# Expert gathers through a ring of eight slots for the first five tiles, ten from the eightieth gather on

## The chip, the cores and the metric

The kernel runs on one core of a Trainium2 chip. The metric is the device time of one launch in microseconds (us), median of several runs. Before the change it is 1595.98 us (three runs, 1595.51 to 1598.66).

## The reference

A two-layer decoder trunk over 272 rows (16 meta tokens ahead of 256 tokens), 1024 features, float32. Layer 0 mixes with sliding-window attention beside latent attention, layer 1 with gated linear attention. Each layer then has a PEER feed-forward part: for each token and each of 8 heads, two top-16 searches over 128 sub-keys give 16 experts out of 16384, and each expert is one row u and one row v:

```python
u = expert_u[idx]                                   # (token, head, 16, 1024)
act = gelu(einsum('thkd,td->thk', u, x))
w = gate * act
out = einsum('thk,thkd->td', w, expert_v[idx])
```

A final RMSNorm follows, and the meta rows are dropped.

## The kernel before

The rows are worked in three blocks: block 0 holds the 16 meta tokens, blocks 1 and 2 hold 128 tokens each. The expert part is cut into 33 tiles (GATHERED). Tile 0 is the 16 meta tokens of layer 0 with their 8 heads spread over 128 partitions; tiles 1 to 8 are block 1, one tile per head, and tiles 9 to 16 block 2 of layer 0; tiles 17 to 24 and 25 to 32 are layer 1. A tile has 16 picks (TOPK), so there are 528 picks, numbered n = 16 g + k for pick k of tile g.

For each pick GpSimd (POOL) issues one indirect DMA, a gather (L647): each of the 128 partitions fetches its own expert's row of u and v, 8 KB, so 1 MB together, into one slot of the ring `uvrow`. RING is 10 slots. Then

- VectorE (DVE) forms the dot product of the u half with the token rows in `xnow` (dot, L1893);
- ScalarE (ACT) takes the gelu (L1438), multiplies by the gate (L1447) and writes a diagonal matrix with the weights (L1457) into one of 8 places `wdiag` (DIAGS);
- TensorE (PE) multiplies that diagonal with the v half, four matmul instructions of 512 columns in the profile for each pick, and sums in PSUM (mix, L1104). In the tiles that carry a mixer, picks 1, 5 and 9 go to VectorE instead (L1900).

The mix (or L1900) is the last use of a slot. The gather of pick n waits for the last use of the pick that had its slot before (wait_second_used), so gather n waits for mix n - 10. The ten semaphores `uv_in` say when a gather has landed. The slot of a pick was chosen so that the first six gathers (FREE_EARLY) fill slots that the attention stage no longer uses; the other slots hold attention buffers, and POOL waits for the end of attention (o_taken) after the sixth gather.

Each engine has its own program, written out by hand in one fixed order. POOL issues the gathers in order of n, and between them does small inverse square roots for the norms (root, L612), for example before gather 8, and in tile 3 between gathers 58 and 59. A tile's gathers also wait for its indices (idx_ready, L1883). VectorE, between its dots of tile i, searches the experts of tile i+1 (choose_keys after dot 1, choose_sums after dot 4, choose_experts after dot 7) and after dot 3 of tile 1 adds the sum of tile 0 to h (add_experts, L1947); PE's first mix of tile 1 waits for that add. TensorE, between the mixes, does the query projections of layer 0 (L1075, in tiles 0, 1 and 4), the attention's output projection of block 2 (L1059, tile 2), transposes (L692) and, in tiles 5, 6 and from 9 on, pieces of the gated linear attention (L703, L1151 and others). SyncE (SP) loads weights of 2 MB into two places `wring` (L571), each as soon as the group two before it was used last.

Of the kernel before, what the change touches and what calls it, by code (L numbers as in the profile page):

```python
# [37 lines left out]
TOPK, N_KEYS, PH = 16, 128, 8  # L38
EXPERTS = N_KEYS * N_KEYS
RING = 10  # L40
DIAGS = 8
FREE_EARLY = 6
SCRATCH = 4096
# [162 lines left out]
def build(nc, io):  # L206
    ctx = ExitStack()
    with ctx:
        def sb(name, shape, dt=F32):
            return ctx.enter_context(nc.sbuf_tensor(name, shape, dt))  # L210

        def sem(name):
            return ctx.enter_context(nc.semaphore(name))
# [3 lines left out]
        top = sb("top", [P, 2, TOPK])  # L217
        arena = sb("arena", [P, RING * 2 * D + DIAGS * P])
        wring = sb("wring", [P, WSLOTS, KC * 512])
# [15 lines left out]
        def part(t, at, *shape):  # L235
            n = int(np.prod(shape))
            ap = t[:, at:at + n]
            if len(shape) == 1:
                return ap
            names = "abcd"[:len(shape)]  # L240
            return ap.rearrange(f"p ({' '.join(names)}) -> p {' '.join(names)}", **dict(zip(names, shape)))

        def const(name):
            at, w = CONST_AT[name]
            return con[:, at:at + w]
# [11 lines left out]
        def take(*shape):  # L257
            nonlocal at
            ap = part(arena, at, *shape)
            at += int(np.prod(shape))  # L260
            return ap
# [24 lines left out]
        v_mla = take(NB, HALF * HD)  # L286
        assert at <= (RING - 1) * 2 * D, at
        uq = part(hn.rearrange("p b d -> p (b d)"), 0, Q_LORA // P, HALF * QD)
# [5 lines left out]
        def acst(name):  # L294
            a, w = CONST_AT[name]
            return acon[:, a - LIVE_CONSTS:a - LIVE_CONSTS + w]
# [3 lines left out]

        uvrow = part(arena, 0, RING, 2 * D)
        wdiag = part(arena, RING * 2 * D, DIAGS, P)
        top_i = sb("top_i", [P, 2, TOPK], U32)
# [11 lines left out]
        idx = sb("idx", [P, 4, TOPK], U32)  # L315
# [87 lines left out]
        og_ready = sem("og_ready")  # L403
        uv_in = [sem(f"uv_in{i}") for i in range(RING)]
        u_used = sem("u_used")
# [38 lines left out]
        def wait_front_emptied(eng, u):  # L444
            eng.wait_ge(front_emptied[FRONT_AT[u] % 2], FRONT_AT[u] // 2 + 1)
# [4 lines left out]
        def col(name, i=0, n=1):  # L450
            a = COLS[name][0] + i
            return cols[:, a:a + n]
# [39 lines left out]
        def mixer_turn(i):  # L492

            for b, first in FIRST.items():
                if 0 <= i - first < len(SCALAR_AT):
                    return b, i - first
            return None, 0

        def by_vector(g):

            return SHARE if mixer_turn(g)[0] and mixer_turn(g)[1] < len(TENSOR_AT) else ()

        def by_tensor(g):
            return [k for k in range(TOPK) if k not in by_vector(g)]
# [6 lines left out]
        def wait_second_used(eng, g, k):  # L511

            if k in by_vector(g):
                eng.wait_ge(v_added, ADDED[g] + by_vector(g).index(k) + 1)
            else:
                eng.wait_ge(v_mixed, MIXED[g] + by_tensor(g).index(k) + 1)

        def slot_of(n):

            return (n + RING - 1) % RING  # L520

        def rows_of(g, k, kind):

            return uvrow[:, slot_of(TOPK * g + k), kind * D:kind * D + D]

        def wait_landed(eng, g, k):

            n = TOPK * g + k
            eng.wait_ge(uv_in[n % RING], 16 * (n // RING + 1))

        block = ctx.enter_context(nc.Block())

# [71 lines left out]
        @block.gpsimd  # L604
        def _(pool):
            n_root = [0]

            def root(ap_in, ap_out, w):

                n_root[0] += 1  # L610
                pool.wait_ge(norm_ms, n_root[0])
                nc.gpsimd.tensor_tensor(ap_out, ap_in, col("neghalf", 0, w), ALU.pow).then_inc(norm_rs, 1)  # L612


            nc.gpsimd.memset(hT[:, :, 0:PAD], 0.0).then_inc(rows_zero, 1)
            pool.wait_ge(cols_in, 32)
            root(small[:, 0:3], small[:, 3:6], 3)
            root(small[:, 6:12], small[:, 12:18], 6)

            def turn_cos(raw, dst):  # L620

                nc.gpsimd.tensor_tensor(dst, raw, acst("cos"), ALU.mult).then_inc(cos_ready, 1)

            def scale_probs(n):

                pool.wait_ge(rden_ready, n + 1)
                for b in (2, 1):
                    a, w = SCORE_AT[b]
                    p = prob[:, n % 6, a:a + w]
                    nc.gpsimd.tensor_scalar(p, p, stat[:, n % 6, 8 + b:9 + b], None, ALU.mult).then_inc(scaled, 1)  # L630

            pool.wait_ge(small_in, SMALL_LOADS * 16)
            wait_front_emptied(pool, ("kr",))
            turn_cos(rope_in[:, 2], kT_rope)
            for i in range(2):
                wait_front_emptied(pool, ("qr", i))
                turn_cos(rope_in[:, i], qT_rope[:, i])
            for n in range(HEADS):
                scale_probs(n)
                if n == 5:  # L640
                    root(small[:, 0:1], small[:, 3:4], 1)
            def gather(g, k):

                n = TOPK * g + k
                if n >= RING:
                    wait_second_used(pool, (n - RING) // TOPK, (n - RING) % TOPK)
                nc.gpsimd.indirect_dma_start(  # L647
                    out=uvrow[:, slot_of(n), :], out_offset=None, in_=io["peer_uv"].rearrange("l e d -> (l e) d"),
                    in_offset=bass.IndirectOffsetOnAxis(ap=idx[:, g % 4, k:k + 1], axis=0)).then_inc(uv_in[n % RING], 16)

            pool.wait_ge(idx_ready, 1)
            for k in range(FREE_EARLY):
                gather(0, k)
            pool.wait_ge(o_taken, PAIRS)

            def small_root(b):
                root(small[:, b:b + 1], small[:, 3 + b:4 + b], 1)

            for i in range(TILES):
                full, turn = mixer_turn(i)  # L660
                pool.wait_ge(idx_ready, i + 1)
                for k in range(0 if i else FREE_EARLY, TOPK):
                    gather(i, k)
                    if k == 7 and i == 0:
                        small_root(1)
                    if k == 10 and i in (3, EARLY, 26):
                        small_root({3: 2, EARLY: 0, 26: 1}[i])
                    if k == 10 and full and turn == 0 or k == 14 and full and turn == 5:
                        small_root(full)
                    if k == 11 and full and turn == 4:  # L670
                        root(gms[:, 0:4], gms[:, 4:8], 4)
            small_root(2)
# [3 lines left out]
        def _(pe):  # L676
# [414 lines left out]
            def mix(g, picks):  # L1091

                layer, b, x = GATHERED[g]
                mine = by_tensor(g)
                for k in picks:
                    if k not in mine:
                        continue
                    first, last_one = x == 0 and k == mine[0], (x == PH - 1 or g == 0) and k == mine[-1]
                    if first:
                        at_least(pe, y_added, (g + PH - 1) // PH)  # L1100
                    wait_landed(pe, g, k)
                    pe.wait_ge(diag_ready, MIXED[g] + mine.index(k) + 1)
                    for i in range(2):
                        last = nc.tensor.matmul(yacc[:, 512 * i:512 * i + 512], wdiag[:, k % DIAGS, :],  # L1104
                                                rows_of(g, k, 1)[:, 512 * i:512 * i + 512], start=first, stop=last_one)
                    last.then_inc(v_mixed, 1)
# [198 lines left out]
        def _(act):  # L1305
# [143 lines left out]
            def diagonal(g, k):  # L1449
# [3 lines left out]
                act.wait_ge(wgt_ready, TOPK * g + k + 1)  # L1453
                before = [n for n in range((TOPK * g + k) % DIAGS, TOPK * g + k, DIAGS) if n % TOPK in by_tensor(n // TOPK)][-1:]
                if before:
                    wait_second_used(act, before[0] // TOPK, before[0] % TOPK)
                nc.scalar.activation(wdiag[:, k % DIAGS, :], ident if g else const("place"), ACT.Copy,  # L1457
                                     scale=wgt[:, g % 2, k:k + 1]).then_inc(diag_ready, 1)
# [679 lines left out]
```

## Time and profile before

| | |
|---|---|
| median of three runs | 1595.98 us (1595.51 to 1598.66) |
| the profiled execution: time, span | 1593.31 us, 1591.5 us |
| granted TensorE clock, mean over the span | 0.943 |
| PE busy | 1351.0 us (85%) |
| DVE busy | 1075.5 us (68%) |
| ACT busy | 652.0 us (41%) |
| POOL busy | 552.9 us (35%) |
| DMA mean rate over the span | 388 GB/s |
| gathers | 528, 553.68 MB, 82.9% of the time of the 16 DMA engines |

The profile is of one execution of the program. The span runs from its first to its last instruction; 1.8 us of the profiled execution's time lie outside it. Busy shares are means over the whole span. From the end of attention on, at about 160 us, the DMA engines are at work in nearly every slice; the page's line of GB/s shows it slice by slice (39.8 us each).

### The profile page before, as it was taken

Reading aid. Unit: us, or ns where it says so; the run is one execution under the profiler, and the core shown is the slowest. Engines: PE = TensorE matmul, PEld = TensorE weight load, DVE = VectorE, ACT = ScalarE, POOL = GpSimd, SP = SyncE. Lnnn points to the kernel's source line nnn. Section 1 sums busy time; section 2 is a strip of 40 time slices with the busy share of each in tenths; the row PEclk is TensorE's granted clock in tenths of the full one; section 3 lists DMA queues with packets and bytes.
Section 4 is the critical chain, followed back from the end, with each engine's and each line's share of the span. In section 5 each row is a group of like instructions: output and inputs, shape, how many; then the busy total and the mean of one; then the engine's idle time right before and its main releaser. Section 6 shows DMA issues by size and latency. Waiting matters only on the chain.

```text
span 1591.5 us, 14945 instructions
## 1 busy us (share of the span) xinstructions
PE 1351.0 (85%) x4114; PEld 646.1 (41%) x4114; DVE 1075.5 (68%) x2615; ACT 652.0 (41%) x1909; POOL 552.9 (35%) x582
## 2 busy tenths in 40 slices
PE   8999989798887598988978589788979687878886
PEld 7755544354333243433444234333435232333332
DVE  2154776777776875768775676867867777767664
ACT  1133444344554445444433436334424444444442
POOL 0035434433433323334243233333333344333331
PEclk9989999999999899999989889999989999999999
DMA  6601999999999999999999999999999999999995
GB/s 253 252 2 62 426 403 424 424 426 426 427 427 426 409 392 362 424 423 424 426 424 422 427 414 419 426 422 419 426 422 428 426 425 413 426 427 426 427 426 240
DMA packets 108104, 617.68 MB, mean 388 GB/s; under 512 B 10956, under 2 KB 11212, under 8 KB 40439
## 3 DMA queue, kind: packets, MB, share of 16 engines
q0 software_dynamic: 76032, 553.68, 82.9%
q1 hardware_dynamic: 31990, 63.05, 10.4%
q8 instruction: 34, 0.56, 0.1%
q14 instruction: 48, 0.39, 0.1%
HBM read 615.65 MB, written 1.05 MB: 387 GB/s over the span
## 4 chain that ended last, share of the span: by engine, by line
PE 42%; DMA 34%; DVE 12%; issue 6%; ACT 4%; POOL 1%; SPq 0%; DVEq 0%; POOLq 0%
DMA arena<-peer_uv,idx 31%; PE bank L1104 22%; PE bank L703 6%; DVE arena L1893 4%; PE bank L742 3%; DMA wring<-gla_w_in 3%; PE bank L1075 3%; POOL arena L647 1%; PE bank L1059 1%; DVE h L1900 1%; ACT arena L1457 1%; PE bank L1151 1%; ACT L1438 1%; ACT L1433 1%; PE bank L845 1%
## 5 line engine op out<-in xcount | busy, mean ns | idle before, releaser
L1104 PE MATMUL bank<-arena 128*128 128x512 f32 x1944 | 936.7, 627 | 168.9 <-ACT arena L1457 138.2
L1893 DVE CUSTOM_DVE_ANT_0 arena<-arena,bank 128x1024 f32<-128x1024 f32 x528 | 637.5, 1219 | 381.8 <-DMA arena<-peer_uv,idx 371.8
L647 POOL DMA_INDIRECT arena<-peer_uv,idx x528 | 512.7, 971 | 845.4 <-PE bank L1104 769.9
L1104 PEld LDWEIGHTS bank<-arena 128*128 128x128 f32 x1944 | 371.3, 199 | 687.7 <-issue 651.6
L1438 ACT ACTIVATE gl<-dots 128x1 f32<-128x1 f32 x528 | 106.0, 201 | 690.9 <-DVE dots L1893 690.3
L1457 ACT ACTIVATE arena<-con,wgt 128x128 f32<-128x128 f32 x486 | 195.2, 402 | 16.0
L1447 ACT ACTIVATE wgt<-gl,gate_e 128x1 f32<-128x1 f32 x528 | 155.5, 295 | 23.2 <-DVE gate_e L1908 3.8
L703 PE MATMUL bank<-wring,hT 128*128 128x512 f32 x256 | 117.2, 612 | 5.8 <-DMA wring<-gla_w_in 5.8
L703 PEld LDWEIGHTS bank<-wring,hT 128*128 128x128 f32 x256 | 50.0, 197 | 69.6 <-issue 62.2
L1900 DVE SCALAR_TENSOR_TENSOR h<-arena,wgt,h 128x1024 f32<-128x1024 f32 x42 | 53.8, 1280 | 7.4 <-ACT wgt L1447 7.4
L612 POOL TENSOR_TENSOR small<-small,feat_cols 128x1 f32<-128x1 f32 (+2 forms) x12 | 7.8, 652 | 124.6 <-DVEq L1643 74.6
L1438 ACT ACT_TABLE_LOAD x39 | 50.0, 1283 | 0.7
L1893 DVE DVE_READ_ACCUMULATOR2_ANT dots<- 128x1 f32 x528 | 43.4, 82 | 0.0
L1433 ACT ACT_TABLE_LOAD x32 | 41.1, 1283 | 0.6
L630 POOL TENSOR_SCALAR arena<-arena 128x272 f32<-128x272 f32 (+1 forms) x32 | 27.0, 862 | 39.8 <-DVE arena L1730 39.8
L742 PE MATMUL bank<-hT,wring 128*128 128x272 f32 x160 | 37.3, 393 | 0.5 <-DVE arena L1699 0.5
L1075 PEld LDWEIGHTS bank<-hT,gws 128*128 128x128 f32 x256 | 31.3, 199 | 4.8 <-issue 3.8
L742 PEld LDWEIGHTS bank<-hT,wring 128*128 128x128 f32 x160 | 30.2, 190 | 6.7 <-issue 0.7
L1075 PE MATMUL bank<-hT,gws 128*128 128x128 f32 x256 | 31.5, 283 | 0.8 <-ACT hT L1309 0.8
L1468 ACT ACTIVATE gws<-bank 128x512 f32<-128x512 f32 x22 | 12.6, 590 | 45.3 <-PE bank L703 43.8
L1075 PEld LDWEIGHTS bank<-hT,wring 128*128 128x128 f32 x256 | 29.5, 192 | 2.0 <-issue 1.9
L1075 PE MATMUL bank<-hT,wring 128*128 128x128 f32 x256 | 29.6, 275 | 0.0
(214 smaller groups left out, 937.4 us busy)
## 6 DMA issues: line engine op xcount, KB each, us to landing
wring<-gla_w_in SPq DMA_DIRECT2D x12, 2048.0 KB, 27.3
arena<-peer_uv,idx POOLq DMA_INDIRECT x528, 17.3
wring<-gla_w_out SPq DMA_DIRECT2D x4, 2048.0 KB, 30.1
wring<-peer_w_query SPq DMA_DIRECT2D x4, 2048.0 KB, 33.5
wring<-attn_w_by_tile SPq DMA_DIRECT2D x3, 2048.0 KB, 9.0
gws<-peer_w_query SPq DMA_DIRECT2D x2, 2048.0 KB, 13.1
wring<-attn_w_out_by_pair SPq DMA_DIRECT2D x2, 2048.0 KB, 10.9
hn<-uq_by_kind SPq DMA_DIRECT2D x1, 1152.0 KB, 15.9
```

The costliest lines, as they stand in the source:

```text
L630: nc.gpsimd.tensor_scalar(p, p, stat[:, n % 6, 8 + b:9 + b], None, ALU.mult).then_inc(scaled, 1)
L647: nc.gpsimd.indirect_dma_start(out=uvrow[:, slot_of(n), :], out_offset=None, in_=io["peer_uv"].rearrange("l e d -> (l e) d"), in_offset=ba ...
L703: last = nc.tensor.matmul(bank[0:parts, b * 512:b * 512 + width], lhs(k), w(k), start=(k == 0), stop=(k == n_k - 1))
L742: last = nc.tensor.matmul(bank[0:parts, b * 512:b * 512 + LIVE], w(k), src(k), start=(k == 0), stop=(k == n_k - 1))
L1075: last = nc.tensor.matmul(bk(u, at * P, at * P + P), w[:, k, (x % 4) * P:(x % 4) * P + P], hT[:, k, b * P:b * P + P], start=(k == 0), stop ...
L1104: last = nc.tensor.matmul(yacc[:, 512 * i:512 * i + 512], wdiag[:, k % DIAGS, :], rows_of(g, k, 1)[:, 512 * i:512 * i + 512], start=first, ...
L1433: nc.scalar.activation(gate_e[:, g % 2, :], best[:, :], ACT.Exp, bias=zs[:, 0:1], accum_out=zs[:, 1:2]).then_inc(gate_exp, 1)
L1438: nc.scalar.activation(gl[:, k:k + 1], dots[:, g % 2, k:k + 1], ACT.Gelu_apprx_tanh).then_inc(gelu_ready, 1)
L1447: nc.scalar.activation(wgt[:, g % 2, k:k + 1], gl[:, k:k + 1], ACT.Copy, scale=gate_e[:, g % 2, k:k + 1]).then_inc(wgt_ready, 1)
L1457: nc.scalar.activation(wdiag[:, k % DIAGS, :], ident if g else const("place"), ACT.Copy, scale=wgt[:, g % 2, k:k + 1]).then_inc(diag_ready, 1)
L1893: v.tensor_tensor_reduce(out=rows, in0=rows, in1=xnow, scale=1.0, scalar=0.0, op0=ALU.mult, op1=ALU.add, accum_out=dots[:, g % 2, k:k + 1] ...
L1900: v.scalar_tensor_tensor(out=h[:, b, :], in0=rows_of(g, k, 1), scalar=wgt[:, g % 2, k:k + 1], in1=h[:, b, :], op0=ALU.mult, op1=ALU.add).t ...
```

## The change

Gathers 0 to 79, those of tiles 0 to 4, go round eight of the ten slots: pick n takes slot (n mod 8 + 9) mod 10, that is slots 9 and 0 to 6. From gather 80 on all ten slots are used in turn. Gathers 80 and 81 take slots 7 and 8, which no gather had before them; gather 82 takes the slot of gather 72, and from there each gather again follows the one ten before it. A gather of tiles 0 to 4 follows the one eight before it. The semaphore of a gather is now that of its slot, and its count is the number of times that the slot was used. These functions are worked out when the program is built; on the chip the same 528 gathers, dots and mixes run in the same order on each engine. What differs is which mix a gather of n = 8 to 79 waits for, that gathers 80 and 81 wait for none, and where the rows lie.

```diff
+SLOTS_FIRST, GROWN = 8, 80
...
         def slot_of(n):
 
-            return (n + RING - 1) % RING
+            if n < GROWN:
+                return (n % SLOTS_FIRST + RING - 1) % RING
+            return (n - GROWN + SLOTS_FIRST + RING - 1) % RING
+
+        def use_of(n):
+
+            return sum(slot_of(m) == slot_of(n) for m in range(n + 1))
+
+        def gather_before(n):
+
+            return next((m for m in range(n - 1, -1, -1) if slot_of(m) == slot_of(n)), None)
...
         def wait_landed(eng, g, k):
 
             n = TOPK * g + k
-            eng.wait_ge(uv_in[n % RING], 16 * (n // RING + 1))
+            eng.wait_ge(uv_in[slot_of(n)], 16 * use_of(n))
...
                 n = TOPK * g + k
-                if n >= RING:
-                    wait_second_used(pool, (n - RING) // TOPK, (n - RING) % TOPK)
+                before = gather_before(n)
+                if before is not None:
+                    wait_second_used(pool, before // TOPK, before % TOPK)
                 nc.gpsimd.indirect_dma_start(
                     out=uvrow[:, slot_of(n), :], out_offset=None, in_=io["peer_uv"].rearrange("l e d -> (l e) d"),
-                    in_offset=bass.IndirectOffsetOnAxis(ap=idx[:, g % 4, k:k + 1], axis=0)).then_inc(uv_in[n % RING], 16)
+                    in_offset=bass.IndirectOffsetOnAxis(ap=idx[:, g % 4, k:k + 1], axis=0)).then_inc(uv_in[slot_of(n)], 16)
```

## Rows read from the trace of the kernel before

**Rows 1.** The page: GB/s in 40 slices; the gathers' queue (packets, MB, share).

```profile
GB/s 253 252 2 62 426 403 424 424 426 426 427 427 426 409 392 362 424 423 424 426 424 422 427 414 419 426 422 419 426 422 428 426 425 413 426 427 426 427 426 240
...
q0 software_dynamic: 76032, 553.68, 82.9%
```

**Rows 2.** Busy time of each engine in stretches, then granted clock, DMA share, GB/s.

```profile
160.00:200.00 40.00, 36.92 (x145) 21.64 (x144) 31.60 (x78) 19.09 (x59) 16.53 (x18) 0.96 1.01 425
200.00:240.00 40.00, 35.92 (x126) 19.66 (x125) 28.82 (x70) 17.01 (x53) 13.88 (x15) 0.91 0.99 403
...
560.00:600.00 40.00, 40.00 (x126) 18.05 (x125) 30.45 (x71) 18.11 (x52) 11.23 (x12) 0.97 0.97 392
600.00:640.00 40.00, 32.62 (x75) 14.22 (x73) 20.80 (x53) 17.38 (x43) 14.71 (x16) 0.91 0.90 363
```

**Rows 3.** Waits from 150 to 460 us: total, times, longest.

```profile
POOL arena L647 <- PE bank L1104: 149.1, 100, 6.8
...
DVE arena L1893 <- DMA arena<-peer_uv,idx: 79.2, 63, 3.2
```

**Rows 4.** The gather's line: time from issue to landing.

```profile
DMA to landing us min/median/max: 5.3/17.3/26.9
```

**Rows 5.** Timeline of POOL, gathers 16, 26, 29, 32, 59, 78: start, duration, idle before.

```profile
190.02 0.94 POOL L647 DMA_INDIRECT arena<-peer_uv,idx  x1 [7.39 <-DVE idx L1883]
...
212.50 0.95 POOL L647 DMA_INDIRECT arena<-peer_uv,idx  x1 [6.83 <-PE bank L1104]
...
222.43 0.95 POOL L647 DMA_INDIRECT arena<-peer_uv,idx  x1 [3.77 <-PE bank L1104]
...
232.09 0.95 POOL L647 DMA_INDIRECT arena<-peer_uv,idx  x1 [4.85 <-PE bank L1104]
...
303.18 0.99 POOL L647 DMA_INDIRECT arena<-peer_uv,idx  x1 [0.19 <-issue]
...
346.71 1.31 POOL L647 DMA_INDIRECT arena<-peer_uv,idx  x1 [4.77 <-PE bank L1104]
```

**Rows 6.** Timeline of DVE: dots 8, 17, the add, dots 26, 30, 31, 32, 76.

```profile
178.40 1.22 DVE L1893 CUSTOM_DVE_ANT_0 arena<-arena,bank 128x1024 f32<-128x1024 f32 x1 [2.72 <-DMA arena<-peer_uv,idx]
...
200.40 1.22 DVE L1893 CUSTOM_DVE_ANT_0 arena<-arena,bank 128x1024 f32<-128x1024 f32 x1 [1.06 <-DMA arena<-peer_uv,idx]
...
207.17 1.22 DVE L1947 TENSOR_TENSOR h<-h,bank 128x1024 f32<-128x1024 f32 x1
...
222.47 1.22 DVE L1893 CUSTOM_DVE_ANT_0 arena<-arena,bank 128x1024 f32<-128x1024 f32 x1 [1.22 <-DMA arena<-peer_uv,idx]
...
232.44 1.22 DVE L1893 CUSTOM_DVE_ANT_0 arena<-arena,bank 128x1024 f32<-128x1024 f32 x1 [1.39 <-DMA arena<-peer_uv,idx]
...
234.92 1.22 DVE L1893 CUSTOM_DVE_ANT_0 arena<-arena,bank 128x1024 f32<-128x1024 f32 x1 [1.25 <-DMA arena<-peer_uv,idx]
...
238.17 1.22 DVE L1893 CUSTOM_DVE_ANT_0 arena<-arena,bank 128x1024 f32<-128x1024 f32 x1 [2.02 <-DMA arena<-peer_uv,idx]
...
357.39 1.22 DVE L1893 CUSTOM_DVE_ANT_0 arena<-arena,bank 128x1024 f32<-128x1024 f32 x1 [1.22 <-DMA arena<-peer_uv,idx]
```

**Rows 7.** Timeline of PE in tiles 0 to 3; a mix is x4.

```profile
177.81 3.60 PE L1104 MATMUL bank<-arena 128*128 128x512 f32 x8
...
186.60 3.60 PE L1104 MATMUL bank<-arena 128*128 128x512 f32 x8
...
208.44 8.43 PE L1104 MATMUL bank<-arena 128*128 128x512 f32 x12 [4.08 <-DVE h L1947]
...
229.43 20.77 PE L1104 MATMUL bank<-arena 128*128 128x512 f32 x48
...
296.57 1.95 PE L1104 MATMUL bank<-arena 128*128 128x512 f32 x4 [0.84 <-ACT arena L1457]
```

**Rows 8.** The chain that ended last, from 500 to 640 us: start, duration, what.

```profile
512.53 16.61 DMA arena<-peer_uv,idx
...
585.61 19.14 DMA wring<-gla_w_in
```

## The prediction

> **What bounds the kernel now.** I read the page's slices first. From the fifth slice on the DMA engines move 400 GB/s and more nearly everywhere [rows 1]. A gather is 553.68 MB / 528 = 1.05 MB, so at 427 GB/s it takes 2.46 us; two dots that both waited for data show the same pitch, nine gathers from 178.40 to 200.40, 2.44 us each [rows 6]. So once the gathers run, the stream of gathers is the clock of the kernel, and each microsecond in which it is empty is lost unless something later gives it back. I then looked, by stretches, for where the stream is the limit: at 160 to 200 us the DMA share is 1.01, at 200 to 240 us 0.99, at 560 to 640 us 0.97 and 0.90 with PE busy for all of the first 40 us [rows 2]. So the stages that the change touches (gathers 8 to 79, the last of them issued soon after 346.71 [rows 5]) are bound by the stream and already touch its edge once.
>
> Next come the waits. In these tiles POOL waits for PE before 100 of its gathers, 149.1 us in total [rows 3]. That looks like slack, since a gather is issued long before its turn (17.3 us from issue to landing in the median, 5.3 at least [rows 4]). The question is how much of it is left where PE is behind. PE is behind in tiles 0 to 2: it owes projections between the mixes, and waits for the add of tile 0 until 208.44; then it works mixes off one after another at 1.72 us each (12 in a row at 229.43, ending in 20.77 us) [rows 7]. A slot is then held not for the dot's and the weight's few microseconds, but for PE's whole arrears. With ten slots this just reaches: gather 32 is issued at 232.09, when gather 31 lands 2.8 us later, and its dot starts 3.25 us after dot 31 instead of 2.44 [rows 5, 6]. That is the one place in these tiles where the stream ran dry before, for 0.8 us.
>
> **The change, part by part.** On the chip nothing is added or removed: the same instructions on the same engines in the same order, the same bytes, the same DMA queue. The counts and slots are worked out when the program is built: 0 us. Gathers 80 and 81 without a wait: 0 us, as the stream is fed in order and gather 79 stands before them. What remains is that gather n of 8 to 79 waits for mix n - 8, two mixes later than before. This gives a reading rule: while PE is behind and its times don't move, gather n goes when gather n + 2 went in the trace of before.
>
> I need the time L from an issue into a nearly empty queue to its landing. Gather 32 gives it: 232.09 to 238.17, 6.1 us to its dot [rows 5, 6]; I take 6.0 for the landing. The bounds are 5.3, the least over all 528 [rows 4], and 7.4, from gather 29 (issued at 222.43, landing three pitches after dot 26 at 222.47, so at 229.8), which did not yet break the stream [rows 5, 6]. A gather n now lands at the later of (gather n - 1) + 2.44 and its issue + L.
>
> Gathers 8 to 13. They wait for mixes 0 to 5; mix 5 ends at 181.4 [rows 7], and gather 13 lands at 178.4 + 5 x 2.44 = 190.6, so it goes 9 us ahead: no cost.
>
> Gather 14 now waits for mix 6, the first of the two at 186.60, done at about 188.45 [rows 7]; POOL follows 0.26 us later: 188.7. It lands at 194.7. In the trace it landed at 178.4 + 6 x 2.44 = 193.05 [rows 6]. Loss 1.65.
>
> Gathers 15 to 23 go 6 us or more ahead of their turn and keep this 1.65. VectorE's dots 17 to 19 and the search between them wait for the data, so the add, at 207.17 [rows 6], comes 1.65 later, and so does PE's first mix of tile 1. That mix starts at half clock: three mixes take 8.43 us there, against 3 x 1.73 = 5.2 at 229.43, and the mean granted clock of that stretch is 0.91 [rows 7, 2]. If the clock comes back at the same moment, part of the time that PE starts later would have been spent at 1.2 GHz anyway; so PE's later mixes move by 0.8 to 1.65. I take 0.9.
>
> Gather 24 goes when gather 26 went, 212.50 [rows 5], plus 1.65 since it needs just that first mix: 214.15, landing 220.15. The stream would have it at 200.4 + 7 x 2.44 + 1.65 = 219.15. Loss 1.0, sum 2.65.
>
> Gather 27 goes when gather 29 went, 222.43 [rows 5], plus 0.9: 223.3, landing 229.3. The stream: 222.47 + 2.44 + 2.65 = 227.55 [rows 6]. Loss 1.8, sum 4.45.
>
> Gather 30 waits for mix 22, first of the twelve at 229.43, done at 231.25 [rows 7]; plus 0.26 and 0.9: 232.4, landing 238.4. The stream: 232.44 + 4.45 = 236.9 [rows 6]. Loss 1.5, sum 5.95.
>
> Gather 32. The 0.8 us that the stream lost here before are no longer lost, for the stream itself is now 6 us later and the gather is issued in time: -0.8, sum 5.15.
>
> From gather 33 on PE takes 1.73 us a mix against 2.44 of the stream, so each release comes 0.7 us earlier against its turn than the one before. Sum **5.2 us**.
>
> After that. By 296.57 PE waits for each diagonal [rows 7], so it follows the stream. A slot is then busy for some 6 us of fetching and about 4 us of use (a dot of 1.22, ACT's three short steps, a mix of 1.95 [rows 6, 7]) out of 8 x 2.44 = 19.5, so nothing is lost while PE's arrears stay under some 9 us. The tightest later place is tile 4 with its projections: gather 76 will go when gather 78 went, 346.71 + 5.2 = 351.9, ready at 357.9, and its turn is 357.39 + 5.2 = 362.6 [rows 5, 6]: 4.7 us to spare. Gather 59 stands behind the root that waits for VectorE (303.18 [rows 5]); VectorE follows the stream, so this moves along. Indices: gather 16, the first of its tile, waited for them until 190.02 [rows 5]; now it waits for mix 8, which follows the two mixes at 186.60 [rows 7], so until about 192.4, and is still 7 us ahead of its turn.
>
> Is the loss given back? The stretches of 560 to 640 us are not bound by the stream. But what runs there is started by it: the chain leads from a gather's landing (512.53, 16.61 us) over VectorE and PE to a load of gla_w_in that is issued after PE's last use of the slot (585.61, 19.14 us) [rows 8]. Every link is later by the same 5.2 us. So the shift stays to the end.
>
> On the fixed part of a gather the row says 6.0 us from issue to landing [rows 5, 6]. The Trainium skill ("DMA: Bandwidth & Descriptors", section "Anatomy of one DMA — SWDGE (gpsimd) path") fits a transfer issued from GpSimd as 2.0 us plus bytes / 436 GB/s, which is 4.4 us for 1.05 MB; the trace's least value, 5.3, speaks against it. By that fit gathers 14, 24 and 27 would be in time, gather 30 alone late, and the sum would be 3 us.
>
> **Against the time.** The profiled execution took 1593.31 us with a span of 1591.5; plus 5.2 gives 1598.5 and 1596.7. The median of the runs is 2.7 us above the profiled execution; the result is compared with the median, so 1595.98 + 5.2 = **1601.2 us**, 0.33% slower. What a measurement of this kernel can tell from no change is 0.2%, 3.2 us.
>
> **The rivals.**
>
> Given back, or never lost (no change, 1596 to 1598). The 100 waits of POOL could be mere early arrivals, and the PE-bound stretches could absorb the rest. For it: most gathers land 10 us and more after their issue. Against it: gather 32 already missed its turn with ten slots [rows 6], and rows 8 show no free link. Chance 0.15.
>
> A shorter start (1597 to 1599.5). L is taken from one gather whose queue was not quite dry, and the least of 5.3 from a single landing too. If a gather into a dry queue starts faster, the loss shrinks: with L at the bare pitch of 2.44 gather 30 alone is late, at 231.5 + 2.44 = 233.95, 1.5 us, less 0.8: 0.7 us. Halfway between that and the 4.1 us of L = 5.3 lie 2.4 us, 1598.4. No landing of the trace is that quick [rows 4]. Chance 0.04. The Trainium skill's fit (page and section above) would put the time here, at 1599.
>
> The loss feeds itself (1604 to 1608). If L in these places is 7.4, gather 14 lands at 196.1, PE restarts 3.05 later, gather 30 lands at 231.5 + 3.05 + 7.4 = 241.95, which is 9.5 late, less 0.8: 8.7 us, 1604.7. A longer idle of PE before the add can also keep it at 1.2 GHz longer, 3.2 us for three mixes [rows 7]. Gather 29 against gather 32 speaks for the smaller L. Chance 0.14.
>
> Faster (below 1592.8). The granted clock falls at many places from tile 5 on, and a shifted schedule may meet its falls elsewhere; one fall costs up to 3.2 us [rows 7]. It decides only if the falls on the chain become three fewer: 3 x 3.2 - 5.2 = 4.4 us gained, 1591.6. Nothing in the profile favours that direction. Chance 0.05.
>
> My forecast, 5.2 us: 0.62.
>
> **How the numbers follow.** The forecast's own range is 1599.5 (L = 5.3: gather 30 lands at 237.4, 4.9 late, less 0.8, so 4.1 in all, and half a microsecond either way in the median) to 1603.5. The wider range takes in part of the no-change case and of the shorter start, and most of the self-feeding case above: 1597.3 to 1605. Slower by over 0.2% needs 1599.2: 0.62 x 0.97 + 0.14 and a little of the first two rivals, 0.75. Within 0.2%: 0.20. Faster: 0.05.
>
> **What would show it.** In the new trace dot 14 starts near 194.7, and dot 15 waits over 1 us for its gather; the add of tile 0 is near 208.8; dots 27 and 30 start near 229.3 and 238.4, each after a wait of more than 2 us; dot 32 comes 2.44 after dot 31; dot 76 is near 362.6 and from there each event is 5 us later than before. POOL waits for PE are longer in total to 300 us, the DMA share at 200 to 240 us falls to about 0.9. It would be wrong if the stream has no gap at gathers 14 and 24, if PE's mixes 16 to 48 move with the stream rather than by 0.9, or if the shift at dot 80 is not the shift at the end.

## The result and the profile after

The change makes the kernel slower. Over 20 runs each its median is 1607.18 us (1597.63 to 1612.49), that of the kernel before 1596.61 us (1587.71 to 1605.18); the ratio is 1.0059 with a 95% interval of 1.0040 to 1.0077, so +9.4 us (6.4 to 12.3); the two medians by themselves lie 10.6 us apart. The forecast was +5.2 us and a range up to 1605.0: the side was right, the size was not. The profiled execution took 1605.27 us, its span is 1603.5 us, 12.0 longer than that of before. All numbers of gathers, dots and mixes below are n as defined above.

The line numbers behind the change are 12 higher: the gather is L659, the dot L1905, the mix L1116, the add L1959. First the stretches of the changed kernel, with the columns of [rows 2]:

```profile
160.00:200.00 40.00, 37.16 (x146) 21.54 (x145) 30.29 (x76) 16.98 (x53) 13.98 (x15) 0.96 0.97 385
200.00:240.00 40.00, 32.64 (x122) 18.48 (x121) 26.61 (x66) 16.44 (x48) 12.38 (x14) 0.91 0.97 378
240.00:280.00 40.00, 40.00 (x96) 17.66 (x95) 26.81 (x68) 16.34 (x49) 16.04 (x17) 1.00 1.01 415
```

From 160 to 240 us 385 and 378 GB/s are moved where it was 425 and 403 [rows 2]; this is (425 + 403 - 385 - 378) / 427 x 40 = 6 us of the stream. From 240 us the gap closes. The DMA share falls less than the rate: by (1.01 + 0.99 - 0.97 - 0.97) x 40 = 2.4 us. So of the 6 us of stream some 2.4 are idle DMA engines, and the rest is time in which they were busy and moved less. The waits from 150 to 460 us:

```profile
POOL arena L659 <- PE bank L1116: 164.9, 97, 9.9
...
DVE arena L1905 <- DMA arena<-peer_uv,idx: 83.6, 65, 3.2
```

POOL waits 164.9 us for PE, against 149.1, and VectorE 83.6 for data, against 79.2 [rows 3]. POOL's timeline shows where; these are gathers 10, 14, 15, 24, 27 and 30:

```profile
178.77 0.95 POOL L659 DMA_INDIRECT arena<-peer_uv,idx  x1 [6.65 <-PE bank L1116]
...
191.43 0.95 POOL L659 DMA_INDIRECT arena<-peer_uv,idx  x1 [6.09 <-PE bank L1116]
193.14 0.95 POOL L659 DMA_INDIRECT arena<-peer_uv,idx  x1 [0.77 <-PE bank L1116]
...
218.13 0.95 POOL L659 DMA_INDIRECT arena<-peer_uv,idx  x1 [9.87 <-PE bank L1116]
...
226.85 0.95 POOL L659 DMA_INDIRECT arena<-peer_uv,idx  x1 [4.34 <-PE bank L1116]
...
236.00 0.95 POOL L659 DMA_INDIRECT arena<-peer_uv,idx  x1 [4.31 <-PE bank L1116]
```

And VectorE's, dots 8, 14, 15, 17, the add, dots 26, 27, 30, 31, 32, 76 and 79:

```profile
180.06 1.22 DVE L1905 CUSTOM_DVE_ANT_0 arena<-arena,bank 128x1024 f32<-128x1024 f32 x1 [2.01 <-DMA arena<-peer_uv,idx]
...
197.09 1.22 DVE L1905 CUSTOM_DVE_ANT_0 arena<-arena,bank 128x1024 f32<-128x1024 f32 x1 [0.77 <-DMA arena<-peer_uv,idx]
...
201.49 1.22 DVE L1905 CUSTOM_DVE_ANT_0 arena<-arena,bank 128x1024 f32<-128x1024 f32 x1 [3.17 <-DMA arena<-peer_uv,idx]
...
206.36 1.22 DVE L1905 CUSTOM_DVE_ANT_0 arena<-arena,bank 128x1024 f32<-128x1024 f32 x1 [1.12 <-DMA arena<-peer_uv,idx]
...
213.13 1.21 DVE L1959 TENSOR_TENSOR h<-h,bank 128x1024 f32<-128x1024 f32 x1
...
230.00 1.22 DVE L1905 CUSTOM_DVE_ANT_0 arena<-arena,bank 128x1024 f32<-128x1024 f32 x1 [1.21 <-DMA arena<-peer_uv,idx]
...
234.46 1.22 DVE L1905 CUSTOM_DVE_ANT_0 arena<-arena,bank 128x1024 f32<-128x1024 f32 x1 [2.77 <-DMA arena<-peer_uv,idx]
...
242.60 1.22 DVE L1905 CUSTOM_DVE_ANT_0 arena<-arena,bank 128x1024 f32<-128x1024 f32 x1 [1.22 <-DMA arena<-peer_uv,idx]
...
245.53 1.22 DVE L1905 CUSTOM_DVE_ANT_0 arena<-arena,bank 128x1024 f32<-128x1024 f32 x1 [1.70 <-DMA arena<-peer_uv,idx]
...
248.09 1.22 DVE L1905 CUSTOM_DVE_ANT_0 arena<-arena,bank 128x1024 f32<-128x1024 f32 x1 [1.33 <-DMA arena<-peer_uv,idx]
...
366.81 1.22 DVE L1905 CUSTOM_DVE_ANT_0 arena<-arena,bank 128x1024 f32<-128x1024 f32 x1 [1.21 <-DMA arena<-peer_uv,idx]
...
374.12 1.22 DVE L1905 CUSTOM_DVE_ANT_0 arena<-arena,bank 128x1024 f32<-128x1024 f32 x1 [1.23 <-DMA arena<-peer_uv,idx]
```

Each of these dots but the add starts up to 0.13 us after its gather landed, as its idle time ends with the DMA. Set against [rows 6], dot 8 is 1.66 us later than before, dot 17 5.96, dot 26 7.53, dot 30 10.16, dot 31 10.61, dot 32 9.92, dot 76 9.42. Dot 79 of the kernel before, for the end of the stretch:

```profile
364.75 1.22 DVE L1893 CUSTOM_DVE_ANT_0 arena<-arena,bank 128x1024 f32<-128x1024 f32 x1 [1.25 <-DMA arena<-peer_uv,idx]
```

So dot 79 is 9.37 us later, 7.71 more than dot 8. The 1.66 us of dot 8 stem from the stage ahead of the ring (the first dot comes 2.75 us later, and PE's mixes 6 and 7 2.67 us) and are chance: see the first experiment. PE, at mixes 6 and 7, at the first mixes of tile 1, and at the twelve in a row:

```profile
189.27 3.60 PE L1116 MATMUL bank<-arena 128*128 128x512 f32 x8
...
214.40 6.89 PE L1116 MATMUL bank<-arena 128*128 128x512 f32 x12 [7.36 <-DVE h L1959]
...
233.85 20.97 PE L1116 MATMUL bank<-arena 128*128 128x512 f32 x48
```

PE now waits 7.36 us for the add, against 4.08 [rows 7]. Its first three mixes of tile 1 take 6.89 us, against 8.43 (granted clock 0.78 against 0.64 over these mixes), so 1.5 us of the later start are had back at the clock: the add is 5.96 us later, the twelve mixes that began at 229.43 begin 4.42 us later.

### The profile page after: what moved, and what is told of

Read it like the earlier page. It is cut to its first block, busy times and chain, and to the rows that moved or that the text cites. A ratio compares the mean times of both kernels' runs of the same rounds, so it can differ in the third digit from the quotient of the medians.

```text
span 1603.5 us, 14944 instructions
## 1 busy us (share of the span) xinstructions
PE 1351.7 (84%) x4114; PEld 644.9 (40%) x4114; DVE 1075.9 (67%) x2615; ACT 652.4 (41%) x1909; POOL 549.3 (34%) x582
## 4 chain that ended last, share of the span: by engine, by line
PE 43%; DMA 33%; DVE 12%; issue 6%; ACT 4%; POOL 1%; SPq 0%; DVEq 0%; POOLq 0%
DMA arena<-peer_uv,idx 30%; PE bank L1116 21%; PE bank L715 6%; DVE arena L1905 4%; PE bank L754 3%; DMA wring<-gla_w_in 3%; PE bank L1087 3%; POOL arena L659 1%; DVE h L1912 1%; ACT arena L1469 1%; PE bank L1046 1%; ACT L1450 1%; PE bank L1163 1%; PE bank L1071 1%; ACT L1445 1%
## 5 line engine op out<-in xcount | busy, mean ns | idle before, releaser
L1116 PE MATMUL bank<-arena 128*128 128x512 f32 x1944 | 935.2, 626 | 175.3 <-ACT arena L1469 139.7
L1905 DVE CUSTOM_DVE_ANT_0 arena<-arena,bank 128x1024 f32<-128x1024 f32 x528 | 637.9, 1219 | 390.9 <-DMA arena<-peer_uv,idx 379.3
L659 POOL DMA_INDIRECT arena<-peer_uv,idx x528 | 508.3, 963 | 863.6 <-PE bank L1116 794.0
L1116 PEld LDWEIGHTS bank<-arena 128*128 128x128 f32 x1944 | 369.3, 199 | 694.3 <-issue 655.0
L1905 DVE DVE_READ_ACCUMULATOR2_ANT dots<- 128x1 f32 x528 | 43.5, 82 | 0.0
```

Of the source, the lines that this page charges most:

```text
L659: nc.gpsimd.indirect_dma_start(out=uvrow[:, slot_of(n), :], out_offset=None, in_=io["peer_uv"].rearrange("l e d -> (l e) d"), in_offset=ba ...
L1905: v.tensor_tensor_reduce(out=rows, in0=rows, in1=xnow, scale=1.0, scalar=0.0, op0=ALU.mult, op1=ALU.add, accum_out=dots[:, g % 2, k:k + 1] ...
```

## The experiments

All ran against the kernel before on the same chip. The stretch from dot 8 to dot 79 is what the change touches; both dots wait for their gathers in every kernel here. Each kernel was profiled once, so a stretch is one execution, and a ratio is of many. The expectations weigh three theories. Fixed start: a gather lands 6 us after its issue at the earliest, and nothing else is lost, as in the prediction. Near-dry: a gather issued with little stream ahead of it is also moved more slowly. Spread: each gather in a ring of eight costs a little.

To set rings at will, the slots were worked out by a list, the same in all these kernels. An entry of NARROW is first gather, end, slots; elsewhere there are ten slots:

```diff
-SLOTS_FIRST, GROWN = 8, 80
+NARROW = [(0, 80, 8)]
...
+                if n >= lag and lag < RING:
+                    s = plan[n - lag]
+                elif idle:
+                    s = idle.pop(0)
+                else:
+                    s = min(used, key=used.get)
```

| kernel | ratio to before (95%) | dot 8 to 31, us | dot 8 to 79, us |
|---|---|---|---|
| before | 1 | 56.5 | 186.4 |
| before again | 0.9995 (0.9968 to 1.0023) | 57.8 | 186.0 |
| changed kernel | 1.0059 (1.0040 to 1.0077) | 65.5 | 194.1 |
| changed again | 1.0095 (1.0058 to 1.0133) | 66.5 | 195.8 |
| eight slots in tiles 0 and 1 alone | 1.0060 (1.0034 to 1.0087) | 65.8 | 194.6 |
| eight slots in tiles 2 to 4 alone | 1.0005 (0.9981 to 1.0028) | 56.7 | 188.9 |
| nine slots, tiles 0 to 4 | 1.0024 (0.9996 to 1.0052) | 60.8 | 189.6 |
| six slots, tiles 0 to 4 | 1.0124 (1.0082 to 1.0166) | 72.1 | 204.7 |
| ten slots, less work on PE | 1.0013 (0.9992 to 1.0034) | 57.3 | 186.3 |
| eight slots, less work on PE | 1.0055 (1.0028 to 1.0081) | 61.1 | 190.2 |
| eight slots, early add | 1.0080 (1.0050 to 1.0111) | 61.0 | 189.8 |
| eight slots, less work on PE, early add | 1.0024 (1.0000 to 1.0048) | 57.5 | 186.4 |
| ten slots, early add everywhere | 1.0025 (1.0002 to 1.0049) | 58.6 | 187.8 |
| ten slots, early add from tile 9 on | 1.0006 (0.9983 to 1.0030) | 58.1 | 188.5 |

**Before again.** The kernel before, no edit.

> The kernel before, unchanged, as a second execution with a profile. Ratio 1.000 within what the runs scatter (0.2 to 0.3%). Its trace shows how much of a shift between two traces is chance: if the 2.7 us that lie between the two profiled executions at gather 0 are chance, this one differs there too, by up to 3 us; gathers 8 to 79 take the same time within 1 us.

The stretch took 186.0 us, 0.3 less than in the first trace, and dot 8 came at 180.23, 1.8 us later than in the first trace of the same kernel. Over all fourteen traces the first dot lies between 156.4 and 165.5 us, with ten slots and with eight. So the shift ahead of dot 8 is chance. The stretch scatters too: the last kernel of the table has the instructions and waits of the kernel before up to gather 79, and its stretch took 188.5 us where 186 were expected. The three traces of this schedule lie within 2.5 us, with a mean of 187.0.

**Changed again.** The slots come from the list, with NARROW as above.

> The changed kernel once more (the same waits and slots, worked out by another function). Ratio 1.004 to 1.008. From gather 8 to 79 the stream takes 7.7 us longer than in the first trace of before, within 1 us; at gather 0 it may be early or late by up to 3 us, as that stage is untouched.

Against the first trace of before, gathers 8 to 79 lose 9.4 us here, 7.7 in the first trace of the change, 8.3 in the kernel that follows: mean 8.5 us, or 7.9 against the mean of 187.0. Ratio and stretch lie a little above what was expected, and the first dot came 6.6 us later than in the first trace of before, not up to 3.

**Where the loss is.**

```diff
-NARROW = [(0, 80, 8)]
+NARROW = [(0, 32, 8)]
```

> Eight slots for gathers 0 to 31 (tiles 0 and 1) alone, ten from gather 32 on. Near-dry theory (a gather issued with less than some 5.5 us of stream ahead of it moves at about 330 GB/s instead of 427 and costs 0.5 to 2 us): all of those gathers lie in tiles 0 and 1, so from gather 8 to gather 79 the stream loses the same 7 to 8 us as the changed kernel against the kernel before, and the whole kernel takes about 1.004 to 1.006 of before. Fixed-start theory of the prediction (a cliff at 6 us, no cost above it): 5.2 us, 1.003. Spread theory (each gather in a ring of eight costs a little): 24/72 of the changed kernel's 7.7 us, 2.6 us, 1.0016.

Its dots 8 and 79:

```profile
185.10 1.22 DVE L1925 CUSTOM_DVE_ANT_0 arena<-arena,bank 128x1024 f32<-128x1024 f32 x1 [1.21 <-DMA arena<-peer_uv,idx]
...
379.72 1.22 DVE L1925 CUSTOM_DVE_ANT_0 arena<-arena,bank 128x1024 f32<-128x1024 f32 x1 [1.27 <-DMA arena<-peer_uv,idx]
```

194.6 us, ratio 1.0060: all of the loss, within the scatter, is made by gathers 8 to 31. The reverse:

```diff
-NARROW = [(0, 80, 8)]
+NARROW = [(32, 80, 8)]
```

> Ten slots for gathers 0 to 31, eight for gathers 32 to 79 (tiles 2 to 4), ten again after that. Near-dry theory: at gather 32 PE's arrears are still 10 us and shrinking, so one to three gathers are near dry: 0.5 to 2.5 us lost to gather 79, whole kernel 1.000 to 1.0015. Fixed-start theory: 0 to 1 us. Spread theory: 48/72 of 7.7 us, 5.1 us, 1.003.

```profile
180.21 1.22 DVE L1925 CUSTOM_DVE_ANT_0 arena<-arena,bank 128x1024 f32<-128x1024 f32 x1 [2.03 <-DMA arena<-peer_uv,idx]
...
369.13 1.22 DVE L1925 CUSTOM_DVE_ANT_0 arena<-arena,bank 128x1024 f32<-128x1024 f32 x1 [1.28 <-DMA arena<-peer_uv,idx]
```

188.9 us: 2.7 more than the two traces of before, most of it at gathers 32 and 33, where PE is still behind. With ten slots the stretch has taken 188.5 us, so this loss is not clear of the scatter. After gather 33, 46 gathers in a ring of eight lose no more than 1 us. The two experiments speak against the spread theory, which wanted 5.1 us here and 2.6, not 8.3, in the one above.

**How much by how many slots.**

```diff
-NARROW = [(0, 80, 8)]
+NARROW = [(0, 80, 9)]
```

> Nine slots for gathers 0 to 79, ten after. Fixed-start theory with 6 us (recurrence over the landings and mixes of the trace of before): 1.8 to 2.4 us lost from gather 8 to 79. Near-dry theory (the same recurrence with 7.5 to 8 us, which stands for the slower transfer): 3.3 to 4.1 us. Whole kernel 1.001 to 1.003 of before, between ten and eight.

```diff
-NARROW = [(0, 80, 8)]
+NARROW = [(0, 80, 6)]
```

> Six slots for gathers 0 to 79, ten after. Many gathers are issued with little ahead of them. Fixed-start theory with 6 us: about 13 us lost from gather 8 to 79. Near-dry theory (7.5 to 8 us): 18 to 20 us, and the gathers that follow a wait show 313 to 350 GB/s while the DMA engines are busy for over 90% of those microseconds. Whole kernel 1.009 or 1.012 of before.

Nine slots lose 3.4 us, six 18.5 from dot 8 on. That is what the near-dry theory had (3.3 to 4.1 and 18 to 20) and not 1.8 to 2.4 and 13, but its figures were worked out with a start of 7.5 to 8 us in the place of 6, so these two runs do not tell a slower transfer from a longer start; and with a scatter of 2.5 us the ring of nine decides nothing. In the ring of six the stretches are:

```profile
160.00:200.00 40.00, 34.28 (x133) 20.84 (x134) 27.08 (x70) 15.63 (x46) 10.44 (x11) 0.91 0.81 311
200.00:240.00 40.00, 30.21 (x111) 16.72 (x110) 25.01 (x62) 13.92 (x39) 11.70 (x12) 0.87 0.83 326
240.00:280.00 40.00, 36.33 (x84) 15.22 (x83) 25.00 (x63) 17.39 (x53) 14.29 (x16) 1.00 0.98 400
```

Over 40 us the share is 0.81 and 0.83, so with six slots the engines are idle for much of the loss. Behind the longest wait (gather 22, packets from 224.42 to 227.32) they move 362 GB/s at a share of 1.01, somewhat more than the 313 to 350 expected. And the ring of six has lost 6 to 7 us more by dot 8, which comes 27.7 us after dot 0 and 20 to 22 in the other traces. But per busy time the rate is 311 / 0.81 = 384 and 326 / 0.83 = 393 GB/s, below the 425 / 1.01 = 421 of [rows 2].

**Whose arrears.** Part of PE's projections left out, first with ten slots, then with eight (NARROW as in the changed kernel). The outputs are then not the reference's, and other experts are fetched. Left out are seven of eight chunks in the query projections of block 1 and six of eight in the output projection of block 2:

```diff
-                    for k in range(KC):
+                    chunks = (0,) if layer == 0 and b == 1 else range(KC)
+                    for k in chunks:
...
-                for k in range(KC // 2 * part, KC // 2 * part + KC // 2):
+                for k in (KC - 1,) if part else (0,):
```

> Ten slots throughout; TensorE's query projections of block 1 in layer 0 work one of eight chunks of features, and the output projection of block 2 two of eight, so 12 and 10 us of PE's work in tiles 0 to 2 are left out and the outputs are not the reference's. Base for the next kernel: gather 32 no longer meets a nearly dry stream, so gathers 8 to 79 take 0.5 to 1.5 us less than before; the rest is unchanged.

The stretch took 186.3 us, as before, not 0.5 to 1.5 less.

> The same work left out, with eight slots for gathers 0 to 79. Arrears theory (eight slots cost only where PE is behind): PE's arrears at gather 14 to 31 are down from 10 to 18 us to 6 to 9 us, so from gather 8 to 79 the stream takes at most 1.5 us longer than in the kernel with ten slots and the same work left out. If eight slots cost for another reason (the slots themselves, a queue that is never deep enough), the 7.7 us stay.

The loss of eight slots fell from 8.5 to 3.9 us (190.2 against 186.3) but not to the 1.5 expected. What was left sat at gathers 12, 16 and 24 to 26. Gather 24 waits for PE's first mix of tile 1, and that waits for the add. That points at the add, not at a projection, for what was left there. It was then moved ahead of the key search, two dots earlier:

```diff
+                    if k == 1 and (i == 1 or GATHERED[i - 1][2] == PH - 1):
+                        add_experts(i - 1)
                     if k == 1 and i + 1 < TILES:
                         choose_keys(i + 1)
...
-                    if k == 3 and (i == 1 or GATHERED[i - 1][2] == PH - 1):
-                        add_experts(i - 1)
```

> Eight slots for gathers 0 to 79 and the early add. PE restarts in tile 1 2 to 3 us earlier, so gathers 24 to 31 are issued 2 to 3 us earlier against their turn. Near-dry theory: of the 8 to 9 us that gathers 8 to 79 lose with eight slots, the 4 to 5 of gathers 24 to 31 fall to 1 to 3; from gather 8 to 79 190 to 192 us, against 194 to 196 with the late add and 186 with ten slots. The gain in tiles 9 and later is that of the ten-slot kernel. A theory in which eight slots cost a fixed amount leaves 194 to 196.

```profile
214.00 3.70 PE L1136 MATMUL bank<-arena 128*128 128x512 f32 x8 [1.31 <-DVE h L1979]
```

PE waits 1.31 us for the add instead of 7.36, and the loss against the two traces of before falls to 3.6 us, nearly all of it before gather 17; against ten slots with the same early add (187.8) it is 2.0. The whole kernel does not show this: its ratio is 1.0080 (1.0050 to 1.0111), no less than the 1.0059 of the changed kernel, so at least 4 us lie outside the stretch. Its one trace has a first dot 5.5 to 8.3 us later than the traces of before; whether that is what the median shows stays open. Both edits together, with eight slots:

> Eight slots for gathers 0 to 79, the early add, and the same work left out as in the other light kernels (seven of eight chunks of block 1's query projections in layer 0, six of eight of block 2's output projection; outputs are not the reference's). The light kernel with eight slots still lost 3.9 us against the one with ten: 1.2 at gathers 10 to 12, 0.8 at 15 and 16, and 2.0 at 24 to 26, which wait for PE's first mixes after the add. With the add early, those 2.0 us should go: from gather 8 to 79 187.5 to 189 us, against 190.2 and, with ten slots, 186.3. If the add is not the cause, 190.

```profile
177.37 1.22 DVE L1926 CUSTOM_DVE_ANT_0 arena<-arena,bank 128x1024 f32<-128x1024 f32 x1 [1.18 <-DMA arena<-peer_uv,idx]
...
363.72 1.22 DVE L1926 CUSTOM_DVE_ANT_0 arena<-arena,bank 128x1024 f32<-128x1024 f32 x1 [1.24 <-DMA arena<-peer_uv,idx]
```

186.35 us, the time of ten slots to the tenth, and less than the 187.5 to 189 expected. Its stretches move 425 and 427 GB/s at a share of 1.01:

```profile
160.00:200.00 40.00, 35.39 (x97) 16.34 (x96) 32.10 (x78) 19.47 (x58) 16.45 (x17) 0.91 1.01 425
200.00:240.00 40.00, 32.70 (x80) 13.63 (x79) 29.10 (x71) 18.22 (x55) 17.00 (x18) 1.00 1.01 427
```

So in this stretch eight slots in themselves cost nothing. The loss is 8.5 us with both arrears, 3.9 and 3.6 with one of them, none without. The ratio of this kernel, 1.0024 (1.0000 to 1.0048), beside 1.0013 of ten slots with the same work left out, agrees within its interval.

**The early add with ten slots.**

> Ten slots throughout as before; VectorE adds the sum of a finished set of tiles to h after dot 1 of the next tile, ahead of its key search, not after dot 3. PE waits for this add with its first mix of tiles 1, 9, 17 and 25: 4.1 us in tile 1, 9.0 in tile 9. If PE's arrears from this wait are what makes the stream slow, PE restarts 2 to 3 us earlier in tile 1 and 5 to 7 us earlier in tile 9, and the stretches from gather 152 to 192 and 272 to 310, 116 to 122 and 110 us in the traces so far, are shorter by 3 to 8 us each. Ratio 0.992 to 0.997 of before. If the arrears come from PE's other work, the ratio is 1.000.

For the second, `i == 1` keeps its add after dot 3:

> As the kernel with the early add and ten slots, but tile 1 keeps its add after dot 3. It tells what tile 1 gives: with ten slots the stream loses at most 1 us up to gather 79, so this kernel should be within 1 us of the other, and its gathers 8 to 79 take 186 us as before.

Neither is faster; the first, at 1.0025, is if anything slower. The add does restart PE earlier in tile 9, with 2.16 us of waiting:

```profile
540.07 3.52 PE L1136 MATMUL bank<-arena 128*128 128x512 f32 x4 [2.16 <-DVE h L1979]
```

against 8.98 us in the kernel before:

```profile
538.40 6.87 PE L1104 MATMUL bank<-arena 128*128 128x512 f32 x11 [8.98 <-DVE h L1947]
```

But gathers 152 to 192 (from the end of dot 150 to the start of dot 192) take 118.4 and 121.1 us, within the 116 to 122 of the other kernels. That expectation failed: PE's arrears after the add are not what makes that stretch long. The stretch ends with a wait for a weight load in either case; the next section has what goes with its length.

## Why the prediction was wrong

**What held.** The place and the mechanism. The stream of gathers is the clock; the change lets a gather wait for a mix two later; this hurts only while PE is behind, in tiles 0 to 2; it is not given back. From dot 79 to dot 143 both kernels take 159.5 us, so the whole shift of the ring arrives at tile 9. Gathers 34 to 79 have time to spare, 80 and 81 bring nothing. PE's start into a lower clock softened its shift, 4.42 after 5.96 us, a saving of 1.5 where I had 0.75. Set against dot 8, PE's later mixes still moved by 2.8 us and not by 0.9, for the add came 4.3 later and not 1.65.

**What failed: the rule for a landing.** The step that failed is the rule that a gather lands at the later of (the gather before) + 2.44 and its issue + 6.0 us. It gave gathers 10 to 15 a loss of 1.65 us; they lost 4.30. The terms, as the dots show them:

| | forecast | measured |
|---|---|---|
| dot 8 to 17 (gathers 10 to 15) | 1.65 | 4.30 |
| dot 17 to 26 (gathers 24, 25) | 1.0 | 1.57 |
| dot 26 to 31 (gathers 27 to 31) | 3.3 | 3.08 |
| dot 32 against 31 | -0.8 | -0.69 |
| dot 32 to 79 | 0 | -0.55 |
| sum | 5.15 | 7.71 |

The first row is 2.65 us short, which is all of the 2.6 us that the sum is short; the other rows cancel. Two gathers make it. Dot 14 comes 17.03 us after dot 8 instead of 6 x 2.44 = 14.64, so 2.4 us are lost where I had 1.65. L was not too small here: from issue to dot gather 14 took 5.7 us (191.43 to 197.09). It was issued 1.0 us later than my sum has it against dot 8, as PE was 2.67 us behind the trace of before and dot 8 only 1.66; that is the chance of the start, not the ring (counted from dot 0, the first trace of the change loses 6.6 us and not 7.7). The larger part, 2.0 us, is gather 15. I put it at nothing because its mix comes 1.7 us behind that of gather 14, but dot 15 is 4.40 us behind dot 14, not 2.44. It took 8.4 us from issue to dot (193.14 to 201.49), with gather 14 ahead of it. The prediction had no term for a transfer that itself takes longer than 2.44 us. Two smaller things: the -0.8 rests on one trace, as in the second trace of before dot 32 comes 2.55 us after dot 31; and dot 30 waited 1.22 us for its data, not over 2.

The queue did run dry ahead of gathers 14 and 24, and the packets were slow behind the gap. Here is the changed kernel from the issue of gather 14 to its first packet, and then in the few us in which the packets of gathers 14, 15, 18 (for comparison) and 24 run, with the columns of [rows 2]:

```profile
191.43:193.07 1.64, 1.64 (x6) 0.90 (x5) 1.64 (x3) 1.61 (x3) 0.94 (x1) 1.00 0.57 230
...
193.07:196.16 3.09, 3.09 (x10) 1.39 (x9) 3.05 (x7) 2.91 (x9) 1.31 (x2) 1.00 0.99 334
196.16:199.20 3.04, 3.04 (x9) 1.37 (x8) 1.39 (x4) 2.73 (x10) 2.00 (x3) 1.00 1.02 348
204.50:206.96 2.46, 2.46 (x6) 0.76 (x4) 1.34 (x3) 0.92 (x4) 1.27 (x2) 1.00 1.03 436
219.84:223.10 3.26, 3.26 (x22) 2.54 (x21) 2.46 (x6) 3.15 (x7) 1.89 (x2) 1.00 0.96 322
```

In the 1.64 us after gather 14's issue the DMA engines are busy for 0.57 of the time: what was ahead of it runs out before its first packet. Then gathers 14, 15 and 24 move at 334, 348 and 322 GB/s, while the DMA share is 0.96 to 1.02. Gather 18, which had 6 us of stream ahead of it, moves at 436. So such a transfer is about a quarter slower, 3.0 to 3.3 us instead of 2.45. Packet by packet, 8 KB take 309 ns on a DMA engine in a full queue and 384 to 396 ns in these three gathers.

Both parts can be added up from the packets, from the first of gather 8 to the first of gather 80. The three eight-slot traces (the change, the change again, tiles 0 and 1 alone) take 7.0 to 8.4 us more than the mean of the three with the ten-slot schedule. Of this 2.5 to 3.1 us are idle DMA engines, and 4.1 to 5.4 us are packets that took longer. In the ring of six it is 10.8 us idle of 16.8. That is also why the share from 200 to 240 us is 0.97 and not the 0.9 that the prediction looked for: I had put down all of the loss as idle time.

How much stream has to be ahead is a matter of more or less. Take the time from a gather's issue to the end of the last data packet of the one before. Over all fourteen traces, of the 828 gathers of 8 to 79 that had 5.5 us or more, 5 had packets slower than 330 ns in the mean; of the 107 with 4 to 5.5 us, 20; of the 73 with less, 53. Little stream ahead does not always make a gather slow. In the kernel with less work on PE and the early add, gathers 10 to 13 had 3.1 to 4.1 us ahead of them and moved at the full rate; there no gap came before them:

```profile
178.78:188.67 9.89, 9.89 (x30) 4.96 (x29) 9.16 (x36) 3.64 (x9) 4.84 (x5) 1.00 1.01 426
```

The Trainium skill's fit, weighed in the prediction ("DMA: Bandwidth & Descriptors", section "Anatomy of one DMA — SWDGE (gpsimd) path"), gives an estimate of 4.4 us for such a transfer and so 3 us for the change. The measurement is further from it than from my 6.0: gather 14 took 5.7 us from issue to dot, and gather 8 in the ring of six, which was issued into an empty queue, 5.4.

**The rivals.** The one that came nearest is that the loss feeds itself, 8.7 us from L = 7.4; its range of 1604 to 1608 us holds the measured time. Part of its chain is in the trace: the add comes later and PE's mixes 2.8 us later. But it starts from L = 7.4, and gather 14 took 5.7. So its size is right in part by luck; what it lacks is the slow transfer of the gather behind. The rivals of no loss and of a shorter start fell, as did the faster one.

**The rest, up to the measured 9.4 us.** The stretch lost 7.7 us in the first trace, 7.9 to 8.5 in the mean of three. The remainder is within the interval. What scatters most after dot 79 is gathers 152 to 192: 116 to 122 us. At their end PE waits for gla_w_in and then does sixteen matmuls. The kernel before, second trace (116.5 us), and the changed kernel (121.7 us):

```profile
604.60 7.13 PE L703 MATMUL bank<-wring,hT 128*128 128x512 f32 x16 [2.94 <-DMA wring<-gla_w_in]
```

```profile
615.81 9.28 PE L715 MATMUL bank<-wring,hT 128*128 128x512 f32 x16 [5.11 <-DMA wring<-gla_w_in]
```

In the first the granted clock is 1.00 throughout, and they took 7.13 us. In the second it is 0.50, that is 1.2 GHz, from 615.81 to 620.00 and 0.98 after that, 9.28 us. The length of the wait does not decide it by itself: after 2.43 us (eight slots in tiles 2 to 4) they took 8.65 us, after 6.36 (eight slots, early add) 8.54. Those sixteen matmuls take 7.13 us in the two traces of 116 us (the kernel before again, and ten slots with less work on PE), and 8.5 to 10.2 us in the twelve others, of 118 to 122 us, the first trace of before among them (9.94 us). The six traces with ten slots up to gather 31 have a mean of 118.5 us in this stretch, the eight others 121.0; the fall is in all eight of these, and in four of the six. Whether the change makes the longer fall likelier or this is chance was not settled. It would add up to 2.5 us.

## What to carry to other kernels

A ring that hides a transfer has to be deep enough for the consumer's worst arrears, not for its mean: eight slots were as good as ten wherever PE kept up, and lost some 8 us in 24 gathers where it didn't. When you estimate a stream that is fed late, count the gaps and also the rate behind each gap: here the gaps were some two fifths of the loss, and the rest hid behind a busy share near 1 with a lower rate in GB/s. And check the first transfer behind each stall and the one after it, not the last of the group.

## What the hardware showed that was not expected

The slower transfer of a gather behind a gap in the queue (322 to 348 GB/s at a DMA share of 0.96 to 1.02, against 436) was not expected; no run tells what in the DMA engines makes it. The stage ahead of the gathers scatters by 9 us from one execution to another (first dot at 156.4 to 165.5 us), although no instruction of it differs.
